# Two plain groups instead of three ahead of the block products of a feed-forward

## The diff under test

A feed-forward has 4 plain tiles and 18 pairs in place of 6 and 16. ScalarE splits inputs 4, 5 and 6 after the third plain tile instead of after the third and fourth, and takes the weight terms of pair 0 in another order, in part ahead of input 6. VectorE makes the low part of input 6 after the weight sums of pair 0 and the last two input sums after four weight low parts, where both stood behind the fourth plain tile. The low part of the last input (3) moves ahead of the low part of the last plain tile. GpSimd no longer waits for the last input ahead of term 1 of pair 1.

```diff
--- before.py
+++ after.py
@@ -35,7 +35,7 @@
 UNIT_KT = 8
 CH = 128
 LEVELS = (64, 32, 16, 8, 4, 2, 1)
-PLAIN_GROUPS = 3
+PLAIN_GROUPS = 2
 TERM_INPUTS = (4, 5, 6, 0, 1, 2, 3)
 C_ORDER = ("c11", "u2", "u3", "u4_c22", "c12", "c21")
 
@@ -406,7 +406,7 @@
 
             eng.wait_ge(pair_loaded[u], 16 * ((2 * l + f) * (NPAIR // 2) + n // 2 + 1))
 
-        HIGH_ORDER = ((4, 6, 0, 1, 5, 2, 3), (0, 1, 2, 3, 4, 5, 6))
+        HIGH_ORDER = ((6, 0, 1, 4, 5, 2, 3), (0, 1, 2, 3, 4, 5, 6))
         DVE_LOWS = ((0, 4), (0, 6), (0, 5), (0, 2), (0, 3)) + tuple((n, j) for n in range(1, NPAIR) for j in (2, 3, 4, 5))
         POOL_LOWS = ((0, 0), (0, 1), (1, 0), (1, 1)) + tuple(
             (m, j) for n in range(1, NPAIR) for m, j in ((n, 6), (n + 1, 0), (n + 1, 1)) if m < NPAIR)
@@ -682,8 +682,6 @@
                             wait(pool, h_ready, l, f * KF + TILE0 + n - 1)
                         elif (n, j) == (1, 0):
                             wait(pool, h_ready, l, f * KF + TILE0 - 1)
-                        elif (n, j) == (1, 1):
-                            wait(pool, xb_ready, l, f * NTERM + NTERM - 1)
                         term_low(l, f, n, j)
                     with pool.Fori(0, DOWN_GROUPS - 1) as i:
                         group(l * GROUPS + DOWN[f] + i, DOWN_KT)
@@ -1448,15 +1446,15 @@
                 for t in range(TILE0 - 1):
                     plain_tile(l, f, t)
                     plain_high(l, f, t)
-                    if t == 2:
-                        xb_split(l, f, 4)
-                        xb_split(l, f, 5)
-                    elif t == 3:
-                        xb_split(l, f, 6)
                     if t < TILE0 - 2:
                         for u in ((1,) if t == 0 else (2 * (t % 2), 2 * (t % 2) + 1)):
                             split_high(g + t // 2 + 1, u, FULL_KT)
-                for j in (4, 6, 0, 1, 5, 2):
+                xb_split(l, f, 4)
+                xb_split(l, f, 5)
+                for j in (6, 0, 1):
+                    term_split(l, f, 0, j)
+                xb_split(l, f, 6)
+                for j in (4, 5, 2):
                     term_split(l, f, 0, j)
                 for n in range(NPAIR):
                     pair_window(l, f, n)
@@ -1930,11 +1928,11 @@
                     plain_product(l, f, TILE0 - 1)
                     xb_low(l, f, 5)
                     term_sum(l, f, 1, 1)
+                    xb_low(l, f, 6)
                     plain_low(l, f, TILE0 - 1)
                     take_c(l, f, n, "c11")
                     take_c(l, f, n, "u2")
                     term_sum(l, f, 1, 2)
-                    xb_low(l, f, 6)
                     take_c(l, f, n, "u3")
                     term_sum(l, f, 1, 4)
                     take_c(l, f, n, "u4_c22")
@@ -1946,8 +1944,7 @@
             def up(l, f):
 
                 behind = {1: lambda: norm_inputs(l, f),
-                          2: lambda: (xb_low(l, f, 0), xb_low(l, f, 1), input_sum(l, f, 1), input_sum(l, f, 2)),
-                          3: lambda: (xb_low(l, f, 2), input_sum(l, f, 3), input_sum(l, f, 4))}
+                          2: lambda: (xb_low(l, f, 0), xb_low(l, f, 1), input_sum(l, f, 1), input_sum(l, f, 2))}
                 for t in range(TILE0 - 1):
                     plain_scale(l, f, t)
                     plain_product(l, f, t)
@@ -1956,8 +1953,11 @@
                         behind[t]()
                 for i in SUM_ORDER[0]:
                     term_sum(l, f, 0, i)
+                xb_low(l, f, 2)
                 for j in (4, 6, 5, 2):
                     term_low(l, f, 0, j)
+                input_sum(l, f, 3)
+                input_sum(l, f, 4)
                 for n in range(NPAIR):
                     pair_window(l, f, n)
                 take_c(l, f, NPAIR - 1, "c21")
```

## The program it belongs to

```python
D_FF = ((8 * D_MODEL // 3 + 127) // 128) * 128

def swiglu(x, w_gu, w_down):
    gate, up = jnp.split(x @ w_gu, 2, axis=-1)
    return (jax.nn.silu(gate) * up) @ w_down

def trunk(x, pos, s_gla, s_ret, norm_g, w1_gu, w1_down, w2_gu, w2_down, ...):
    for l in range(DEPTH):
        n = norm_g[l]
        x = x + 0.5 * rmsnorm(swiglu(rmsnorm(x, n[0]), w1_gu[l], w1_down[l]), n[1])
        m, S_a, S_r = mixer(rmsnorm(x, n[2]), pos, ...)
        x = x + rmsnorm(m, n[3])
        x = x + 0.5 * rmsnorm(swiglu(rmsnorm(x, n[4]), w2_gu[l], w2_down[l]), n[5])
```

## Baseline

| what | value |
|---|---|
| time, median of 3 | 2150.16 us (2149.36 to 2150.28) |
| the profiled execution: its time / its span | 2151.11 us / 2149.3 us |
| TensorE matmul (PE) busy | 2108.2 us, 98% |
| VectorE (DVE) busy | 1305.0 us, 61% |
| ScalarE (ACT) busy | 943.1 us, 44% |
| GpSimd (POOL) busy | 861.3 us, 40% |
| chain that ended last | PE 89%, DVE 6%, issue 2%, ACT 1%, POOL 1% |
| granted TensorE clock, mean | 0.998 |

### Profiler output for the unedited kernel

The page is one execution under the profiler, slowest core; times in us unless marked ns, Lnnn a source line. Parts: engine busy times, 40 slices in busy tenths (PEclk is TensorE's granted clock), DMA queues, the critical chain, the costliest instruction groups (busy, mean ns, idle before and its releaser), DMA issues.

```text
span 2149.3 us, 43012 instructions
## 1 busy us (share of the span) xinstructions
PE 2108.2 (98%) x17095; PEld 2080.4 (97%) x17095; DVE 1305.0 (61%) x1995; ACT 943.1 (44%) x1727; POOL 861.3 (40%) x708
## 2 busy tenths in 40 slices
PE   8999999999999999999999999999999899999998
PEld 8999999999989999999999999999999899999998
DVE  5988700587367888840189885007863788888102
ACT  4445433442354554543354454334424454545323
POOL 3433344443315433344544334453432345233442
PEclk9999999999999999999999999999999999999999
DMA  5234442322234233442423345332322343344422
GB/s 151 79 107 130 140 146 85 95 79 70 69 97 138 70 89 115 131 157 85 118 61 89 109 126 168 117 110 62 82 67 60 103 131 89 89 120 123 156 87 75
DMA packets 389341, 224.54 MB, mean 104 GB/s; under 512 B 9780, under 2 KB 380264, under 8 KB 387880
## 3 DMA queue, kind: packets, MB, share of 16 engines
q1 hardware_dynamic: 372208, 213.19, 33.9%
q10 hardware_dynamic: 16952, 8.81, 1.5%
HBM read 200.41 MB, written 21.56 MB: 103 GB/s over the span
## 4 chain that ended last, share of the span: by engine, by line
PE 89%; DVE 6%; issue 2%; ACT 1%; POOL 1%; DMA 0%; DVEq 0%; SPq 0%; POOLq 0%; ACTq 0%
PE ps L717 53%; PE ps L774 29%; PE ps L949 1%; DVE x L1996 1%; DVE xb L1799 1%; DVE y L1990 1%; POOL w_lo L636 1%; DVE xs_lo L1750 1%; PE ps L1111 0%; DMA x_tok<-in_x_prompt_dram 0%; ACT o_hi L1629 0%; PE ps L1023 0%; PE ps L1128 0%; DVE v_rows L2255 0%; PE ps L1050 0%
## 5 line engine op out<-in xcount | busy, mean ns | idle before, releaser
L636 POOL TENSOR_TENSOR w_lo<-raw,w_hi 128x384 fp32r<-128x384 f32 (+1 forms) x452 | 558.7, 1246 | 678.1 <-ACT w_hi L1317 678.1
L1317 ACT ACTIVATE w_hi<-raw 128x384 fp32r<-128x384 f32 (+1 forms) x452 | 247.0, 559 | 456.6 <-PE ps L717 451.7
L774 PE MATMUL ps<-xb,w_hi 128*128 128x272 f32 x2048 | 388.6, 288 | 1.2 <-DVE w_lo L1854 0.9
L717 PE MATMUL ps<-xs_hi,w_hi 128*128 128x288 f32 (+1 forms) x1568 | 345.3, 292 | 4.6 <-DVE xs_lo L1750 4.2
L717 PE MATMUL ps<-xs_hi,w_lo 128*128 128x288 f32 (+1 forms) x1568 | 340.3, 288 | 0.0
L717 PE MATMUL ps<-xs_lo,w_hi 128*128 128x288 f32 (+1 forms) x1568 | 339.6, 288 | 0.0
L774 PEld LDWEIGHTS ps<-xb,w_hi 128*128 128x128 f32 x2048 | 322.5, 189 | 2.3 <-issue 1.5
L774 PE MATMUL ps<-xb,w_lo 128*128 128x272 f32 x1024 | 295.8, 289 | 0.0
L717 PEld LDWEIGHTS ps<-xs_hi,w_hi 128*128 128x128 f32 x1568 | 257.2, 188 | 11.5 <-DVE xs_lo L1750 6.2
L717 PE MATMUL ps<-h_hi,w_lo 128*128 128x256 f32 x1272 | 267.2, 289 | 0.0
L717 PE MATMUL ps<-h_lo,w_hi 128*128 128x256 f32 x1272 | 266.1, 288 | 0.0
(11 more groups left out here) (264 smaller groups left out, 3761.7 us busy)
## 6 DMA issues: line engine op xcount, KB each, us to landing
raw<-in_w_gu_dram SPq DMA_DIRECT2D x176, 512.0 KB, 4.2
raw<-in_w_in_dram SPq DMA_DIRECT2D x56, 512.0 KB, 3.8
raw<-in_w_down_dram SPq DMA_DIRECT2D x64, 384.0 KB, 3.4
raw<-in_w_down_dram SPq DMA_DIRECT2D x64, 320.0 KB, 3.1
h_away<-low_away SPq DMA_DIRECT2D x44, 272.0 KB, 4.5
h_lo<-h_away SPq DMA_DIRECT2D x8, 1088.0 KB, 8.1
raw<-in_w_out_dram SPq DMA_DIRECT2D x16, 512.0 KB, 3.9
ret_state<-in_state_ret_dram SPq DMA_DIRECT2D x8, 512.0 KB, 6.6
```

Of the source, the lines that this page charges most:

```text
L636: pool.tensor_tensor(lo, raw[:, u, k0:k0 + n, :], hi.bitcast(F32), ALU.subtract)\
L717: mm = pe.matmul(bank_part(bank, a), w, v[:, k, TOK[a]], start=(start and n == 0), stop=(stop and n == 2))
L774: mm = pe.matmul(ps[:, j, 0:TH], w[j][:, k, :], xb[:, c_, part, k, :], start=(k == 0 and m == 0), stop=(k == KH - 1 and m == 2))
L1317: act.activation(hi, raw[:, u, k0:k0 + n, :], ACT.Copy).then_inc(hi_split, 1)
```

## Timing with the edit

New time over old: 1.0157, so slower.

With the change the kernel takes 2183.53 us (median of 4, 2183.01 to 2184.56) against 2149.93 us (median of 4): the ratio is 1.0157, 95% interval 1.0145 to 1.0170. It is 33.6 us slower, 8.4 us for each of the four feed-forwards. The forecast was 2176 us, between 2160 and 2192. Of all executions told here one, of the kernel with matmuls without use, fell in a slow state (2950.85 us at a granted clock of 0.654) and is left out.

What follows compares the result with a forecast made beforehand. It took TensorE to bound the kernel around the change, with VectorE's preparation against the saving: each feed-forward loses about 9.5 us and gains 3.0, plus 6.5 us, four times 26 us. Forecast 2176 us, 8 times in 10 between 2160 and 2192.

Steps and rivals of the forecast that it cites:

- The saving of TensorE: Block products: two plain tiles per feed-forward become pairs, so TensorE's own work falls by 3.0 us, 12 us over four.
- The direction: Whole kernel: slower by 26 us, chance 0.9; chance of faster 0.07, within 0.2% 0.03.
- what term 2 needs: VectorE's preparation for the first pair's third product: 13 us from 1801.1, so ready at 1814.3.
- the low part for term 3: VectorE ahead of the first pair's fourth product: two input sums, a tile scaling and two low parts, another 5.7 us.
- a sum of inputs with GpSimd idle: VectorE's preparation of the first pair: an estimated 1.3 us, against 2.4 beside GpSimd.
- The weight low parts: VectorE's preparation of the first pair: four of them ahead of the third product, about 0.7 us each.
- terms 0 and 1 are ready about then: First pair: its first two products are ready about when the last plain tile ends, 1805.1, and last until 1808.1.
- wait 6 us at term 2 and 4 us at term 3: TensorE in the first pair: waits for VectorE of 6 us at the third product and about 4 us at the fourth.
- The loss of TensorE between its last plain product and the end of the pairs: Per feed-forward: about 11 to 12 us of waits, 1 to 2 us from later products, against 1.7 us before.
- the net loss: Per feed-forward: loses about 9.5 us by waits, before the gain of 3.0.
- The lowered clock: TensorE around its waits: longer waits may cost more, though a slow TensorE is partly hidden behind VectorE; no size given.
- the earlier low part of the last input: VectorE: might remove today's wait; with faster VectorE, only 2 us of waits per feed-forward and 2139 us.

## Review

### Why the prediction was right, and where a step of it was not

**The main cause.** The kernel became 33.6 us slower because VectorE's preparation for the first block product is serial and takes longer than the plain tiles that are left can cover. TensorE stands for 9.1 us ahead of the first block product of the last feed-forward (36.9 us in all four), with VectorE busy in nearly all that time. Three runs bear this out. With three plain groups put back and nearly all else of the change kept the kernel took 2157.0 us: 26.5 us less, though TensorE has 12 us of matmuls more. With VectorE's sums of input blocks cut to 4 of 272 columns, which took 2.2 us of its work out ahead of the first product, the wait fell by 2.2 us, from 9.12 to 6.96 (2169.9 us). With VectorE's chain made 1.4 us longer by another order, the weight sums ahead of the input sums, a feed-forward became 1.4 us longer (2189.5 us), though its first wait was 3.6 us shorter.

**The saving of TensorE was real and small.** The prediction put it at 3.0 us per feed-forward: two tiles of 96 matmuls become two pairs of 84. The page shows 96 matmuls less, which is that number over four feed-forwards (24 each), and at the measured step of 0.126 us it is 3.0 us.

**The direction and the chain were right.** Of the seven products of the first pair (terms 0 to 6), the prediction had VectorE finish what term 2 needs 26.8 us after the start of the normed inputs (its terms add up to 26.6), and the low part for term 3 about 5.7 us later. Measured were 27.1 us (1840.41 - 1813.31) and 5.5 us. It estimated 1.3 us for a sum of inputs with GpSimd idle: the third and fourth took 1.28 us. Its second sum, which it counted at that price, ran beside GpSimd and took 2.23 us. The weight low parts came every 0.60 us in place of its 0.7, which made up for a part, and so the total was only 0.3 us off.

**The step that failed: "terms 0 and 1 are ready about then".** The prediction had TensorE run two of seven products right behind the plain tile and then wait 6 us at term 2 and 4 us at term 3. In fact it could not start at all: the first product writes PSUM bank 0, where a sum of weight blocks still lay, and waits until that sum's reader on VectorE, the low part of term 5 and third of four in line, is done at 1839.8 us. Term 1 would have had to wait as well: its bank held another sum, whose low part was done at 1838.6. One wait of 9.1 us stands in place of those two. The Trainium skill, in "PSUM — Partial Sum Buffer", section "PSUM bank collisions raise a hardware error", says that two engines at work at once in one bank and the same quarter of its partitions raise an error, whatever the address, and that it is simplest to guard a whole bank. No run here shows such an error; the trace shows the guard's price, as a start at 1840.0, right behind 1839.8 us. The place of the wait mattered little for the sum, since the same chain sets when term 3 can start; the prediction did not say so, and that its waits added up was luck in part. With the weight sums moved ahead the first wait was 5.5 us, and 3.7 us came back at term 3.

**What was sized too small.** The loss of TensorE between its last plain product and the end of the pairs was put at 11 to 12 us per feed-forward, against 1.7 us before the change. It was 14.2 in the last feed-forward: 204.3 us from 1830.8 to 2035.15, where 1512 matmuls need 190.1. That is 9.1 us of wait, 1.7 us for matmuls at 1.2 GHz, 1.9 us in four short waits at pairs 1 and 2, and about 1.5 us at restarts that were not taken apart. The waits alone, 11.0 us, are what was forecast; the other 3.2 us were not in the sum. By place, 10.9 us were lost up to the start of term 3 at 1846.1, where the prediction had 10, and 3.3 us behind it, where it had 1 to 2. Counted in the same way, the loss before the change was 3.5 us in that feed-forward (172.4 us from 1829.25 to 2001.67, where 1344 matmuls need 169.0). So the net loss was 10.8 us there, and 11.4 us in the mean of the four (8.4 + 3.0), where the prediction had 9.5: that is the 26 us against 33.6. The Trainium skill, "TensorE: Matmul & The Clock Gate", section "What's actually happening", says that the array's clock falls to half when it stands idle; the trace agrees, with a granted clock of 0.50 in the later part of the wait and for 3.5 us behind it.

**The lowered clock has no price of its own.** With 18 matmuls without use in the wait the clock stayed at 2.4 GHz and the kernel took 2183.8 us, as without them. The time won by fast matmuls was spent three terms later in a wait for VectorE.

**The new order costs, too.** The prediction held the earlier low part of the last input for a possible gain. With three plain groups the new order is 7.7 us slower than the old one (2157.0 against 2149.3 us). It takes the wait for the last input (1.9 us in the last feed-forward) away, and moves two input sums and a low part out of the time in which VectorE has room into the time in which it is late; waits of 1.0, 0.2, 0.7, 0.6 and 0.4 us appear at term 3 and at pairs 1 and 2. This price is read from that one run, in which ScalarE also split two inputs later than in either kernel; which of the moved instructions makes it was not tried. Two plain groups with the old order were not run, so how much of the 33.6 us the order makes in the changed kernel stays open.

### What to carry to other kernels

A stage that saves matmuls but needs operands prepared has a lead time, and the plain work ahead of it is its cover: before cutting the cover, add up the serial work of the preparing engine from its latest input on, and set it against what is left. Here two of the tiles, 24 us of cover, were given up for 3 us of matmuls per feed-forward. From the first low part of an input to the point at which TensorE could start stood 12.9 us of serial work, and 3.9 us of plain tile were left to cover it: the difference is nearly the wait of 9.1 us. When TensorE is to write a bank, look up who still reads that whole bank; and as long as one engine's chain binds, as VectorE's did here, neither the place of a wait nor the clock of the waiting engine changes the sum.

### What the runs showed of the hardware

Beside GpSimd an instruction of VectorE with two inputs in SBUF took about 1 us longer, in each of three sizes. The same sum of inputs took 2.38 us beside GpSimd and 1.28 us alone, and cut to 16 of 1088 elements it still took 1.26 us beside GpSimd and 0.17 us alone; a weight sum of 128x512 went from 0.69 to 1.78 us. The Trainium skill, "SBUF — State Buffer", section "SBUF: two separate sides", says that the two share a pair of ports under an exclusive lock held for the whole instruction. The trace agrees: what is added, 1.0 to 1.1 us, is near the length of one GpSimd instruction (1.3 us where it ran alone) and does not grow with the work. So moving such instructions of VectorE in front of others changes which of them meets GpSimd: with the weight sums moved ahead they took 1.8 us, and the input sums fell to 1.3.
